# The first 32 expert weight tiles are issued in the mixing stage of a hybrid block, and a wait moves to the first gather

## The diff under test

A helper names the n-th tile of the 384. `phase_mix` sets up the ring and its semaphores; once all products with `w_out` are done, its SyncE program issues the first 32 tiles (`4 * KT * T // D`, the places that `u_hi`, `u_lo`, `w_hi` and `w_lo` take), behind the last store of `x2`. `phase_experts` leaves these 32 out. GpSimd's wait for the stored `h2` rows moves from the end of `phase_mix` to just before the first gather.

```diff
+def expert_rows(a, n):
+    e, i = divmod(n, KT + FF // P)
+    if i < KT:
+        return a["w13"][0, e, i * P:(i + 1) * P, :]
+    return a["w2"][0, e, (i - KT) * P:(i - KT + 1) * P, :]
...
 def phase_mix(nc, kept, a, dram, u, u_at):
+    early = 4 * KT * T // D
...
+        ring = Arena(nc, "p6", fixed)("ring", [P, RING, D])
+        ring_in = [nc.alloc_semaphore(f"p6_w_in{i}") for i in range(RING)]
         @blk.sync
...
             sp.wait_ge(x1_made, TT)
             sp.dma_start(dram["x2"][(TT - 1) * P:T, :], x1[:, TT - 1]).then_inc(x1_out, 16)
+            sp.wait_ge(done, 2 * TT)
+            for n in range(early):
+                sp.dma_start(ring[:, n], expert_rows(a, n)).then_inc(ring_in[n], 16)
             sp.wait_ge(x1_out, 16 * TT)
         @blk.gpsimd
...
                 pool.dma_start(dram["h2"][i * P:(i + 1) * P, :], h2[:, i % 2]).then_inc(h2_out[i % 2], 16)
-            for i in range(2):
-                pool.wait_ge(h2_out[i], 16 * TT // 2)
...
 def phase_experts(nc, kept, a, dram, out, ring, w_in, early, h2_out):
         @blk.sync
...
-                    if i < KT:
-                        src = a["w13"][0, e, i * P:(i + 1) * P, :]
-                    else:
-                        src = a["w2"][0, e, (i - KT) * P:(i - KT + 1) * P, :]
-                    sp.dma_start(ring[:, slot(e, i)], src).then_inc(w_in[slot(e, i)], 16)
+                    if e * NP + i < early:
+                        continue
+                    sp.dma_start(ring[:, slot(e, i)], expert_rows(a, e * NP + i)).then_inc(w_in[slot(e, i)], 16)
         @blk.gpsimd
...
             pool.wait_ge(g2_in, 32)
+            for i in range(2):
+                pool.wait_ge(h2_out[i], 16 * TT // 2)
             gather_x(0)
```

More of the change, by code:

```diff
@@ L58 @@
 NB = MAX_JOBS + 1
+RING = 40
 KEEP_CLEAR = FF // P * D * 4
@@ L1431, in _ @@
             route(TT - 1)
+    return ring, ring_in, early, h2_out
 def routing(nc, kept, start, rows_at, ps_pos, ps_cnt, ps_base, ps_tok):
@@ L1608, in routing, with phase_experts @@
     return programs, sb.at, table_made, tokens, tokens_made, row_weight, row_weight_made
-def phase_experts(nc, kept, a, dram, out):
+def phase_experts(nc, kept, a, dram, out, ring, w_in, early, h2_out):
     sb = Arena(nc, "p6", kept.end)
@@ L1618, in phase_experts @@
     NP = KT + FT
-    NS = 40
-    ring = sb("ring", [P, NS, D])
+    NS = RING
+    sb.at += NS * D * 4
     ring_at = kept.end
@@ L1636, in phase_experts @@
         ps_up, ps_s, ps_x, ps_y = ps("up"), ps("s"), ps("x"), ps("y")
-        w_in = [sem(f"w_in{i}") for i in range(NS)]
         x_in, y_out, g2_in, xb_cleared = sem("x_in"), sem("y_out"), sem("g2_in"), sem("xb_cleared")
@@ L1906, in build @@
     u, u_at = phase_pool(nc, kept, a, dram, hT_hi, hT_lo)
-    phase_mix(nc, kept, a, dram, u, u_at)
-    phase_experts(nc, kept, a, dram, out)
+    ring, ring_in, early, h2_out = phase_mix(nc, kept, a, dram, u, u_at)
+    phase_experts(nc, kept, a, dram, out, ring, ring_in, early, h2_out)
 NAMES = ["x", "c", "ada_w", "ada_b", "norm1_g", "w_in", "pool_w", "pool_scale", "conv_w", "conv_b", "dt_bias", "a_log",
```

## The program it belongs to

```python
x = x + g1 * mixer(h, ...)                       # ends with u @ w_out
h = rmsnorm(x, norm2_g[l]) * (1.0 + sc2) + sh2
x = x + g2 * hier_moe(h, ...)                    # group softmax, top 1 group, top 2 of 8 experts
return rmsnorm(x, final_norm_g)

def expert_block(args):                          # w13: 32 x 1024 x 1024, w2: 32 x 512 x 1024
    xb, e = args
    a, g = jnp.split(xb @ w13[e], 2, axis=-1)
    return (jax.nn.silu(a) * g) @ w2[e]
```

## The kernel as it stood

| what | value |
|---|---|
| time, median of 3 runs | 2032.8 us |
| time of the profiled execution | 2030.67 us |
| its span in the profile | 2029.0 us |
| TensorE matmuls, busy | 1878.0 us (93%) |
| VectorE, busy | 936.0 us (46%) |
| ScalarE, busy | 519.6 us (26%) |
| GpSimd, busy | 490.8 us (24%) |
| issue of the first expert weight tile | 1405.94 us |

### Profiler output for the unedited kernel

One profiled execution on the slowest core, in us unless ns is written; L12 is line 12 of the kernel. 1 busy time (PEld: TensorE's weight loads), 2 busy tenths in 40 slices (PEclk: granted clock), 3 DMA queues, 4 the chain that ended last, 5 costly groups with the idle time before them and its releaser, 6 DMA issues. The chain is left out here.

```text
span 2029.0 us, 26117 instructions
## 1 busy us (share of the span) xinstructions
PE 1878.0 (93%) x9165; PEld 1245.4 (61%) x9165; DVE 936.0 (46%) x1190; ACT 519.6 (26%) x946; POOL 490.8 (24%) x476
## 2 busy tenths in 40 slices
PE   5879989999998999889999999896899999999993
PEld 2458768877886887668788888686433333333331
DVE  2746665665567366737623132644433323323233
ACT  2323422441244124413321111311011111111112
POOL 0010720261046005400000000100344444444442
PEclk9989999999999999989999999897699999999997
DMA  9832312222231213221122221544999999799995
GB/s 318 272 98 59 103 46 73 73 89 61 58 90 64 74 52 104 73 98 42 52 73 63 61 72 31 175 149 147 407 400 376 390 396 390 285 391 390 396 385 186
DMA packets 198438, 358.40 MB, mean 177 GB/s; under 512 B 16902, under 2 KB 125142, under 8 KB 198342
## 3 DMA queue, kind: packets, MB, share of 16 engines
q1 hardware_dynamic: 175046, 304.13, 41.3%
q0 software_dynamic: 14064, 28.77, 5.2%
q10 hardware_dynamic: 9234, 24.16, 3.8%
HBM read 335.22 MB, written 29.90 MB: 180 GB/s over the span
## 5 line engine op out<-in xcount | busy, mean ns | idle before, releaser
L104 PE MATMUL p_pair<-p_hT_hi,p_w_hi 128*128 128x512 f32 x1024 | 416.2, 406 | 17.0 <-POOL p_w_lo L595 14.2
L106 PE MATMUL p_pair<-p_hT_hi,p_w_lo 128*128 128x512 f32 x1024 | 401.1, 392 | 0.0
L105 PE MATMUL p_pair<-p_hT_lo,p_w_hi 128*128 128x512 f32 x1024 | 400.8, 391 | 0.0
L1864 PE MATMUL p_up<-p_ring,p_xT 128*64 128x512 f32 x1504 | 336.0, 599 | 0.7 <-ACT p_xT L1765 0.7
L104 PEld LDWEIGHTS p_pair<-p_hT_hi,p_w_hi 128*128 128x128 f32 x1024 | 193.6, 189 | 65.1 <-issue 27.1
L1864 PEld LDWEIGHTS p_up<-p_ring,p_xT 128*64 128x64 f32 x1504 | 104.5, 138 | 198.9 <-issue 197.8
L105 PEld LDWEIGHTS p_pair<-p_hT_lo,p_w_hi 128*128 128x128 f32 x1024 | 193.7, 189 | 45.2 <-issue 6.7
L106 PEld LDWEIGHTS p_pair<-p_hT_hi,p_w_lo 128*128 128x128 f32 x1024 | 193.4, 189 | 41.5
L1875 PE MATMUL p_y<-p_w,p_sT 128*64 128x512 f32 x768 | 175.4, 598 | 1.0 <-ACT p_sT L1773 1.0
L1808 DVE SCALAR_TENSOR_TENSOR p_th<-p_th,p_up 128x256 f32<-128x256 f32 x47 | 19.8, 421 | 337.4 <-ACT p_th L1769 337.4
L1817 DVE COPY p_w<-p_ring 128x1024 f32<-128x1024 f32 x188 | 130.7, 695 | 37.4 <-PE p_y L1875 37.0
(11 more groups left out here) (329 smaller groups left out, 2712.1 us busy)
## 6 DMA issues: line engine op xcount, KB each, us to landing
p_ring<-in_w SPq DMA_DIRECT2D x384, 512.0 KB, 15.9
p_raw<-in_w_in SPq DMA_DIRECT2D x64, 512.0 KB, 4.1
p_ada<-in_ada_w SPq DMA_DIRECT2D x24, 1024.0 KB, 8.1
p_seg<-acs_rows ACTq DMA_DIRECT2D x32, 512.0 KB, 4.2
p_x<-in_x SPq DMA_DIRECT2D x16, 512.0 KB, 8.7
p_raw<-in_w_branch_ssd SPq DMA_DIRECT2D x16, 512.0 KB, 3.4
p_exp_l<-exp_rows ACTq DMA_DIRECT2D x56, 128.0 KB, 2.9
acc_ssd<-p_acc SPq DMA_DIRECT2D x8, 512.0 KB, 2.7
```

The source lines that it names most:

```text
L104: pe.matmul(out, hi, rhs_hi, start=start, stop=False)
L105: pe.matmul(out, hi, rhs_lo, start=False, stop=False)
L106: return pe.matmul(out, lo, rhs_hi, start=False, stop=stop)
L1864: mm = pe.matmul(ps_up[h * BLOCK:(h + 1) * BLOCK].rearrange("t (m n) -> t m n", m=2), xT[:, k % 4, k // 4], w[:, :, h], start=(k == 0), st ...
```

## Expected

The prediction took the handover from mixing to expert stage, set by the last engine to leave, as the bound. 17.7 us lost minus 3.2 us regained gave 14.5 us on 2032.8: 2047 us, 8 chances in 10 between 2037 and 2052 us.

## Timing with the edit

The edit cost 0.67% of the run time.

The kernel became slower: 2045.85 us (median of 4 runs, 2043.99 to 2046.04) against 2032.35 us before (4 runs, 2028.86 to 2033.35); the ratio is 1.0067, with a 95% interval of 1.0054 to 1.0079. The profiled execution took 2045.73 us, its span is 2044.1 us. TensorE's busy time stayed the same (1878.0 us before, 1878.2 us after).

What follows compares the result with a forecast made beforehand.

Steps and rivals of the forecast that it cites:

- 17.7 us lost: At the mixing stage's end: SyncE finishes near 1423.3 us, all engines wait, so routing and everything behind begin 17.7 us later.
- 3.2 us given back: At the first gather: with 32 tiles nearly in, queues are almost free, so most of TensorE's 3.2 us wait goes.
- The handover is set by the last engine to leave the mixing stage: Between mixing and expert stage: no engine starts experts until all leave mixing; before, VectorE was last at 1405.6 us.
- The queue paces the issuer: SyncE's first weight loads: after 26, each takes 1.31 us to issue; the 32nd is out 33.7 us after the first.
- Earlier weights buy nothing in the expert stage: Expert stage: TensorE waits for no weight tile; idle before up and down products is 0.7 and 1.0 us, on ScalarE.
- The moved wait for the stored rows costs nothing: Before the first gather: the moved wait costs nothing, since the gather comes tens of microseconds after the stores.
- The opposing way: SyncE's early issues: 32 at 0.33 us end at 1400 us, before VectorE; kernel takes 2030 us; no separate chance given.

## Review

### Why the prediction was right

The kernel got slower by 13.5 us because SyncE, which issues the 32 early weight tiles, was held by its queue for 33.07 us and so was through with the mixing stage only at 1423.92 us, 16.6 us after VectorE had the logits, the last other work of the stage; all engines had to wait for it before routing could start. The prediction was 2047 us, between 2037 and 2052, and 2045.85 us was measured. It was right in the mechanism too, and not by luck: its two terms, 17.7 us lost and 3.2 us given back, were measured as 17.3 and 3.4 us. "Handover" below is SyncE's first load in the expert stage. Point by point:

- **The handover is set by the last engine to leave the mixing stage.** This held. With the early weights left out and SyncE held instead by sixteen loads of 4 KB, each waited for, the handover came 8.0 us late and the time rose by 9.7 us (6.3 to 13.2).
- **The queue paces the issuer, in the end at 1.31 us a tile, and the 32 take 33.7 us.** They took 33.07 us: 7.2 us for the first 13, 1.36 us for each of the other 19. With 12 early tiles the issues took 6.69 us and ended before the stage did, and the time did not move (ratio 1.0004, interval 0.9995 to 1.0014). With 22 they took 19.14 us, the handover was 3.3 us late and the time rose by 5.1 us. So the loss begins, between 12 and 22 tiles, where the issues outlast the 16.7 us that the stage has left after its last store, and it is larger with 32 than with 22.
- **The handover moves by 17.7 us.** It moved by 17.3, from 16.7 to 34.0 us after the last store.
- **Most of the 3.2 us at the first gather comes back.** All of it did: from handover to first up product 36.3 us instead of 39.7, and TensorE's wait for the gathered rows is gone. With 12 or 22 early tiles the weight transfers ran into the gather (401 to 405 GB/s while it was under way), and 3.1 and 3.3 us of waiting stayed; with 32 they were over before it (4 GB/s from 1450 to 1455 us).
- **Earlier weights buy nothing in the expert stage.** It held: 583.3 us from first up product to the end in both, and no TensorE wait on a weight tile in either.
- **The moved wait for the stored rows costs nothing.** With this wait moved and no early tile the ratio was 1.0003 (0.9993 to 1.0012).
- **The opposing way, 32 issues at 0.33 us each,** did not come about: 0.33 us was the shortest of the 32 issues, and their median was 1.07 us.

The 17.3 us come from the held issuer and not from the weight traffic as such. In the mixing tail the traffic cost half a microsecond at most: the logits came 16.2 to 16.9 us after the last store with 12, 22 and 32 early tiles, and 16.4 us before. And with the same 32 tiles split between SyncE and ScalarE, the DMA engines moved 414 GB/s from 1400 to 1410 us, against 415 with SyncE alone, yet the handover came 26.7 us after the last store and not 34.0.
The Trainium skill, page "DMA: Bandwidth & Descriptors", section "Issuing engines are not separate DMA queues", says that loads issued from several engines run on the same 16 DMA engines, and that a second issuer saves only the sequencer's time of issuing, which it calls "usually small relative to the DMA itself". The unchanged rate agrees with the first half; in this kernel the issuing time, 1.36 us a tile after the first 13, was not small, and 7.3 us of it was saved by the second issuer.

### What to carry to other kernels

Before moving loads ahead of a stage's end, read how long the issuer is held, not only where the data goes: past the first dozen of 512 KB loads, each held its engine here for 1.25 to 1.4 us, about the time of its transfer, and an engine that leaves late keeps all others out of the next stage. Count what fits between the last thing the issuer must do and the stage's own end; here 18 of the 32 tiles were out at 1405.7 us and 20 at 1408.0 us, with the logits at 1407.3 us (the kernels that ran had 12, 22 and 32). And ask what the data is early for: the consumer never waited for it, so the most that could be won was the 3.2 us in which another transfer stood behind the stream.

The Trainium skill, page "DMA: Bandwidth & Descriptors", section "Rules for kernel authors", advises to issue a DMA early and to wait for it late. In these runs the early issues were free only where they were over before the stage was (12 tiles, ratio 1.0004); where they outlasted it, the issuing itself lay on the path to the next stage (22 tiles, 5.1 us; 32 tiles, 13.5 us).

### What the runs showed that was not expected

- With 16 of the 32 loads issued by GpSimd, its issues were out after 8.34 us, at 0.53 us each, so its queue did not hold it. But the stage ended only at 1438.8 us, when the transfers had run dry (a share of 0.88 from 1432 to 1436 us, 0.11 behind it). With ScalarE issuing 14 of the 32 in GpSimd's place the stage ended 0.4 us after the last issue, 17 us or more before the last of its loads landed. That GpSimd leaves a stage only when what it issued has landed is the reading that fits both; it was not tried alone, without SyncE's early tiles, and is not shown.
- That same kernel, the slowest at 2059.4 us, had its issues over soonest of all kernels with 32 early tiles, at 1405.5 us, before the logits at 1406.6 us.
- A round trip of a 4 KB load, issued by SyncE and waited for, took 1.5 us in the mixing tail (sixteen of them, the last issued 22.6 us after the first).
